# A four-layer decoder trunk: longer block pipelines, with the oldest block's stage first in a step

### Which function is being tuned?

```python
def _run_group(x, c, ...):
    for i in range(4):
        sh1, sc1, g1, sh2, sc2, g2 = _adaln(c, w_ada[i], b_ada[i])       # silu(c) @ w + b
        h = _rmsnorm(x, norm_mix[i]) * (1 + sc1) + sh1
        if i % 2 == 0:      # causal mean over 2, 4, 8, 16 rows minus h, grouped matmul, scale, @ w_out
            out = _pool_mixer(h_ext, ...)
        else:               # u, v = h @ w_in; v = layernorm(v); out = (u * (tril(w_s) @ v + b_s)) @ w_out
            out, v = _gmlp_mixer(h, ...)
        x = x + g1 * out
        h = _rmsnorm(x, norm_ffn[i]) * (1 + sc2) + sh2
        x = x + g2 * ((silu(h @ ffn_w_gate[i]) * (h @ ffn_w_up[i])) @ ffn_w_down[i])
    return _rmsnorm(x, norm_final), ...
```

### What does the change do?

- In a step, the stages are listed from the oldest block to the newest. Each stage is a list of units, and `weave` runs all units of one part before those of the next; the bounds `lo` and `hi` of a part are not used.
- `norm_a` is two parts (eight squares, eight sums), `norm_b` three (root, eight scales, eight shifts).
- Each mixer has one pipeline. That of a gMLP layer holds v, u and the output projection with empty stages (`later`) between them. In all four layers the first gate and up tile (`gates`) is the last stage.
- In a gMLP layer the sample rows of v come before the first prompt tile instead of after the last. In a pooling layer the last tile of a block is mixed at the end of its own block.
- Weight tiles are freed inside the last block's stage. At the start eight modulation tiles (`ada`) are loaded first, and each one used starts a load from a list (`early`); in layer 0 four tiles follow in each of steps 4 to 7.
- A pair of PSUM banks taken at once is in three places taken as two single banks.

```diff
+def weave(parts):
+    for units, n, _, _ in parts:
+        for _ in range(n):
+            next(units, None)

-    def pipeline(stages, i, first=0):
+    def pipeline(stages, i=None, ada_steps=()):
         for step in range(len(order) + len(stages) - 1):
-            if i is not None and step >= first:
-                ada_ahead(i, 2)
-            for k, stage in enumerate(stages):
+            parts = []
+            for k in reversed(range(len(stages))):
                 if 0 <= step - k < len(order):
-                    stage(order[step - k])
+                    parts += stages[k](order[step - k])
+            if step in ada_steps:
+                parts.append((ada_part(i, 4), 4, 0.5, 1.0))
+            weave(parts)

+    def norm_a(key):
+        return lambda b: [(squares(key)(b), 8, 0.0, 0.85), (sums(key)(b), 8, 0.12, 0.95)]
     def norm_b(i, wh):
...
+        return lambda b: [(root(b), 1, 0.0, 0.02), (scaled(b), 8, 0.03, 0.85), (shifted(b), 8, 0.12, 0.95)]

+    def gates(i):
+        def units(b):
+            if b == order[0]:
+                load(("gate", i, 0))
+                load(("up", i, 0))
+            for fc in range(2):
+                p.gate_up(i, 0, 0, fc, b)
+                yield
+        return each(2)(units)

+    before = each(tiles)(fetch)
     for i in range(cfg.DEPTH):
         n1 = [norm_a((i, 0)), norm_b(i, 0)]
-        n2 = [norm_a((i, 1)), norm_b(i, 1)]
+        n2 = [norm_a((i, 1)), norm_b(i, 1), gates(i)]
         if i == 0:
             plan.pool(i)
             p.pool_prep(i)
-            pipeline([xload] + n1 + [pool(i), later, outproj(i)] + n2, i, 6)
+            pipeline([before] + n1 + [pool(i), later, outproj(i)] + n2, i, (4, 5, 6, 7))
         elif i % 2 == 0:
             plan.pool(i)
             p.pool_prep(i)
-            pipeline([before] + n1 + [pool(i), outproj(i)] + n2, i)
+            pipeline([before] + n1 + [pool(i), outproj(i)] + n2)
         else:
             plan.gmlp(i)
             p.gmlp_prep(i)
-            late = []
-            pipeline([before] + n1 + [v_rows(i, late)], i)
-            v_rest(i, late)
-            u(i)
-            pipeline([outproj(i)] + n2, i)
+            pipeline([before] + n1 + [v_rows(i), later, u(i), later, later, outproj(i)] + n2)
         ada_need(i, 5)
         if i == 0:
             p.history()
         before = ffn(i)
-    pipeline([before, norm_a("fin"), final], None)
+    pipeline([before, norm_a("fin"), each(1)(final)])
```

More of the change, by code:

```diff
@@ L122 @@
     xload: Callable = skip
-    norm_a: Callable = skip
-    norm_b: Callable = skip
+    norm_square: Callable = skip
+    norm_sum: Callable = skip
+    norm_rstd: Callable = skip
+    norm_scale: Callable = skip
+    norm_shift: Callable = skip
     pool_prep: Callable = skip
@@ L200, in walk @@
     ada = {"layer": 0, "next": 0}
+    loaded = set()
     def load(tile):
-        plan.get(tile)
-        p.load(tile)
+        if tile not in loaded:
+            loaded.add(tile)
+            plan.get(tile)
+            p.load(tile)
     def free(tile):
         plan.put(tile)
+    early = [("grp", 0, 0)] + [("ada", 0, t) for t in range(8, 12)] + [("out", 0, t) for t in range(4)]
+    early += [("ada", 0, t) for t in range(12, 24)]
     def ada_pop(n=1):
@@ L220, in ada_pop @@
                 p.ada_scale(i, 1)
+            if i == 0 and early:
+                load(early.pop(0))
             ada["layer"], ada["next"] = (i + 1, 0) if t == 23 else (i, t + 1)
@@ L229, in ada_ahead, with ada_part, each, tiles @@
             ada_pop(n)
-    def pipeline(stages, i, first=0):
+    def ada_part(i, n):
+        for _ in range(n):
+            ada_ahead(i, 1)
+            yield
+    def pipeline(stages, i=None, ada_steps=()):
         for step in range(len(order) + len(stages) - 1):
-            if i is not None and step >= first:
-                ada_ahead(i, 2)
-            for k, stage in enumerate(stages):
+            parts = []
+            for k in reversed(range(len(stages))):
                 if 0 <= step - k < len(order):
-                    stage(order[step - k])
+                    parts += stages[k](order[step - k])
+            if step in ada_steps:
+                parts.append((ada_part(i, 4), 4, 0.5, 1.0))
+            weave(parts)
+    def each(n, lo=0.0, hi=1.0):
+        return lambda units: lambda b: [(units(b), n(b) if callable(n) else n, lo, hi)]
+    def tiles(b):
+        return len(cfg.parts(b))
     begun = set()
-    def xload(b):
+    def fetch(b):
         if ("x", b) not in begun:
@@ L246, in xload, with squares, sums, units @@
                 p.xload(tt)
-    def norm_a(key):
-        def stage(b):
+                yield
+    def squares(key):
+        def units(b):
+            if (key, b) not in begun:
+                for c in range(8):
+                    p.norm_square(key, b, c)
+                    yield
+        return units
+    def sums(key):
+        def units(b):
             if (key, b) not in begun:
                 begun.add((key, b))
[L252 to L256, removed]
+                for c in range(8):
+                    p.norm_sum(key, b, c)
+                    yield
+        return units
+    def norm_a(key):
+        return lambda b: [(squares(key)(b), 8, 0.0, 0.85), (sums(key)(b), 8, 0.12, 0.95)]
     def norm_b(i, wh):
-        def stage(b):
+        def root(b):
             ada_need(i, 3 * wh + 1)
-            p.norm_b(i, wh, b)
-        return stage
+            p.norm_rstd((i, wh), b)
+            yield
+        def scaled(b):
+            for c in range(8):
+                p.norm_scale(i, wh, b, c)
+                yield
+        def shifted(b):
+            for c in range(8):
+                p.norm_shift(i, wh, b, c)
+                yield
+        return lambda b: [(root(b), 1, 0.0, 0.02), (scaled(b), 8, 0.03, 0.85), (shifted(b), 8, 0.12, 0.95)]
     def outproj(i):
-        def stage(b):
+        def units(b):
             if b == order[0]:
@@ L269, in stage, with units @@
                     load(("out", i, t))
[L270 to L274, removed]
+            for oc in range(8):
+                p.outproj(i, b, oc)
+                if b == order[-1] and oc % 2:
+                    free(("out", i, oc // 2))
+                yield
+        return each(8)(units)
     def pool(i):
         late = []
-        def stage(b):
+        def units(b):
             if b == order[0]:
-                if i:
-                    load(("grp", i, 0))
+                load(("grp", i, 0))
                 p.pool_weights(i)
-            if cfg.blocks[b].sample:
                 plan.sample_row(i)
                 p.pool_sample(i)
+                yield
             for tt in cfg.tiles(b):
@@ L297, in stage, with v_rows, units @@
                 free(("grp", i, 0))
-        return stage
-    def v_rows(i, late):
-        def stage(b):
+            yield
+        return each(lambda b: tiles(b) + 1)(units)
+    def v_rows(i):
+        late = []
+        def units(b):
+            if b == order[0]:
+                for t in range(4):
+                    load(("v", i, t))
+                plan.v_sample(i)
+                p.v_sample(i)
+                yield
             for tt in cfg.tiles(b):
-                if tt == 0:
-                    for t in range(4):
-                        load(("v", i, t))
                 plan.v(i, tt)
@@ L310, in stage, with units @@
                     p.v_mix(i, late.pop(0))
[L311 to L319, removed]
-    def u(i):
[L322 to L326, removed]
+                yield
+            if b == order[-1]:
+                for t in range(4):
+                    free(("v", i, t))
+                while late:
+                    p.v_mix(i, late.pop(0))
+                    yield
+        return each(lambda b: tiles(b) + 2 * (b == order[-1]))(units)
+    def u(i):
+        def units(b):
+            for oc in range(8):
+                if b == order[0] and oc % 2 == 0:
+                    load(("u", i, oc // 2))
+                p.u_tile(i, oc, b)
+                if b == order[-1] and oc % 2:
+                    free(("u", i, oc // 2))
+                yield
+        return each(8)(units)
     def down(i, gi):
         grp = cfg.ffn_groups[gi]
-        def stage(b):
+        def units(b):
             if b == order[0]:
@@ L335, in stage, with units @@
                     load(("down", i, t))
[L336 to L340, removed]
+            for oc in range(8):
+                p.down(i, gi, b, oc)
+                if b == order[-1] and oc == 7:
+                    for t in grp:
+                        free(("down", i, t))
+                yield
+        return units
+    def gates(i):
+        def units(b):
+            if b == order[0]:
+                load(("gate", i, 0))
+                load(("up", i, 0))
+            for fc in range(2):
+                p.gate_up(i, 0, 0, fc, b)
+                yield
+        return each(2)(units)
     def ffn(i):
@@ L344, in ffn @@
```

(218 more changed lines are left out.)

136 lines of the change are left out of this document (45 added, 91 removed).

### Where does the old version spend its time?

The page is one execution under the profiler, slowest core; times in us unless marked ns, Lnnn a source line. Parts: engine busy times, 40 slices in busy tenths (PEclk is TensorE's granted clock), DMA queues, the critical chain, the costliest instruction groups (busy, mean ns, idle before and its releaser), DMA issues.

```text
span 2980.3 us, 47518 instructions; the slowest of 8 cores (2964.7 to 2980.3 us)
## 1 busy us (share of the span) xinstructions
PE 2679.6 (90%) x16975; PEld 1556.6 (52%) x16975; DVE 1235.8 (41%) x2728; ACT 745.9 (25%) x1460; POOL 212.0 (7%) x273
## 2 busy tenths in 40 slices
PE   3586999999779899999977899999888989999996
PEld 2453555555555455655544455555465545555543
DVE  1655232333674523233366424232476452424245
ACT  2525101111630610110154510101262061010122
POOL 1010101000000000101000000101000000000000
PEclk9697999999989899999988999999998999999985
DMA  9466435444124133444210343435212122321202
GB/s 187 73 93 97 61 53 82 68 64 58 22 30 78 29 57 57 71 79 64 30 23 8 57 73 54 68 57 82 40 23 37 22 38 35 43 37 21 36 23 92
DMA packets 188476, 165.52 MB, mean 56 GB/s; under 512 B 5267, under 2 KB 149067, under 8 KB 188218
## 3 DMA queue, kind: packets, MB, share of 16 engines
q0 software_dynamic: 165200, 137.77, 31.7%
q1 hardware_dynamic: 23050, 24.72, 2.9%
HBM read 291.39 MB, written 10.67 MB: 101 GB/s over the span
## 4 chain that ended last, share of the span: by engine, by line
PE 80%; DVE 6%; ACT 5%; issue 5%; DMA 2%; SPq 2%; DVEq 0%; ACTq 0%; POOL 0%; POOLq 0%
PE ps L960 21%; PE ps L966 21%; PE ps L979 20%; PE ps L948 6%; PE ps L935 4%; PE ps L899 2%; ACT sq L1033 2%; DMA wsl<-w_ada 2%; SPq L1492 1%; PE ps L992 1%; ACT hT L1061 1%; PE ps L802 1%; PE ps L772 1%; DVE small L1328 1%; DVE tmp L1213 1%
## 5 line engine op out<-in xcount | busy, mean ns | idle before, releaser
L960 PE MATMUL ps<-hT,wsl 128*128 128x512 bf16 (+3 forms) x3520 | 691.2, 340 | 0.0
L966 PE MATMUL ps<-hT,wsl 128*128 128x512 bf16 (+3 forms) x3520 | 687.3, 338 | 0.0
L1388 DVE TENSOR_TENSOR wk<-ps,sq 128x512 bf16<-128x512 f32 (+3 forms) x440 | 257.8, 588 | 953.5 <-PE ps L966 942.9
L979 PE MATMUL ps<-wk,wsl 128*128 128x512 bf16 (+3 forms) x3520 | 627.5, 341 | 23.6 <-DVE xT L1228 17.7
L1114 ACT ACTIVATE sq<-ps 128x512 bf16<-128x512 f32 (+3 forms) x440 | 225.4, 515 | 1433.2 <-PE ps L960 1433.1
L1228 DVE SCALAR_TENSOR_TENSOR xT<-ps,mod,xT 128x512 f32<-128x512 f32 (+2 forms) x640 | 405.0, 642 | 332.3 <-PE ps L979 247.2
L979 PEld LDWEIGHTS ps<-wk,wsl 128*128 128x128 bf16 x3520 | 346.3, 99 | 297.4 <-issue 31.6
L966 PEld LDWEIGHTS ps<-hT,wsl 128*128 128x128 bf16 x3520 | 345.1, 98 | 271.4 <-issue 2.4
L960 PEld LDWEIGHTS ps<-hT,wsl 128*128 128x128 bf16 x3520 | 343.4, 98 | 272.5 <-issue 4.6
L1033 ACT ACTIVATE sq<-xT 128x512 bf16<-128x512 f32 (+3 forms) x360 | 167.8, 535 | 445.8 <-PE ps L802 282.5
L948 PE MATMUL ps<-wk,wsl 128*128 128x512 bf16 (+3 forms) x1280 | 232.2, 343 | 8.8 <-DVE xT L1228 6.4
(11 more groups left out here) (99 smaller groups left out, 1191.6 us busy)
## 6 DMA issues: line engine op xcount, KB each, us to landing
wsl<-w_ada POOLq DMA_DIRECT2D x96, 512.0 KB, 11.5
wsl<-ffn_w_gate POOLq DMA_DIRECT2D x44, 512.0 KB, 7.4
wsl<-ffn_w_up POOLq DMA_DIRECT2D x44, 512.0 KB, 8.5
wsl<-ffn_w_down POOLq DMA_DIRECT2D x44, 512.0 KB, 7.7
xT<-xp SPq DMA_DIRECT2D x16, 512.0 KB, 9.7
wsl<-gmlp_w_in POOLq DMA_DIRECT2D x16, 512.0 KB, 10.2
yp<-arena SPq DMA_DIRECT2D x16, 512.0 KB, 2.6
wsl<-pool_w_out POOLq DMA_DIRECT2D x8, 512.0 KB, 7.9
```

The source lines that it names most:

```text
L960: ins = pe.matmul(ps[:, pg, 0:n], wcols(("gate", i, t))[:, k, fc * 128:(fc + 1) * 128], hT[:, k, span(b)], start=k == 0, stop=k == 7)
L966: ins = pe.matmul(ps[:, pu, 0:n], wcols(("up", i, t))[:, k, fc * 128:(fc + 1) * 128], hT[:, k, span(b)], start=k == 0, stop=k == 7)
L979: ins = pe.matmul(ps[:, p, 0:n], wrows(tile)[:, kk % 2, oc * 128:(oc + 1) * 128], wk[:, kk, span(b)], start=kk == 0, stop=kk == nk - 1)
L1388: dve.tensor_tensor(out=wk[:, wc, span(b)], in0=ps[:, banks.place.get(("up", i, t, fc, b), 0), 0:n], in1=sq[:, sq_ring.place.get(("silu", ...
```

### What were the times without the change?

| | before |
|---|---|
| time, median of 3 runs (lowest, highest) | 2982.1 us (2978.57, 3023.35) |
| profiled execution | 2981.87 us |
| span of the slowest core in it | 2980.3 us |
| TensorE (PE) busy | 2679.6 us, 90% |
| VectorE (DVE) busy | 1235.8 us, 41% |
| ScalarE (ACT) busy | 745.9 us, 25% |
| mean granted TensorE clock of the cores | 0.942 to 0.946 of full speed |
| PE's share of the chain that ended last | 80% (DVE 6%, ACT 5%) |

### Did it help?

Run time went up by 8.9%.

| | before | after |
|---|---|---|
| time, median | 2980.4 us (4 runs, 2978.6 to 3023.4) | 3246.4 us (4 runs, 3243.7 to 3247.8) |
| ratio after / before, 95% interval | | 1.0894, 1.0872 to 1.0915 |
| profiled execution | 2981.87 us | 3245.02 us |
| span of the slowest core | 2980.3 us | 3243.5 us |
| PE busy; span less busy | 2679.6; 300.7 us | 2702.2; 541.3 us |

The account below looks back on a forecast made before the run. The prediction took TensorE to bound the kernel, standing in the mixers' norms for ScalarE and VectorE. From 2982 us it added 223 (320 less 65.4 and 31.7), took off 50 and added 20: 3175 us, range 3030 to 3270 for 8 in 10.

Parts of the forecast that it names:

- The chain, 320 us: Norms in the mixers: TensorE stands 10.0 us for scales, shift and squares in 32 steps, 320 us in all.
- What was already paid, 65.4 and 31.7 us: Subtracted from 320 us: existing waits of the sums for squares, 65.4 us, and of pooling's mix for copies, 31.7 us.
- The 2.5 us that the prediction names for one norm before: Kernel before, one norm: only five squares, paced by three buffers, are waited for, some 2.5 us in all.
- What the longer pipelines give back, 50 us: Pipeline ends in the mixers and the start of the loads: an estimated 50 us less.
- the three gains that it named: Chain behind u and v, last norm's tail partly covered by the first gate tile, earlier loads: 50 us together.
- The clock, 20 us: TensorE standing more often may be granted a lower clock: 20 us added.
- The strongest way to the other side, 2880 us: Mixers: VectorE and ScalarE run ahead, older blocks' matmuls cover the chain, about 2880 us; faster by over 2%: chance 0.14.

### Why was the prediction right, and where its sum was off?

The prediction was slower, 3175 us, within 3030 to 3270; measured were 3246.4 us against 2980.4 us, a ratio of 1.0894. Its direction and its mechanism held; one term of its sum, the gain of the longer pipelines, was wrong, and two others were off.

The main cause is the order of the stages in a step. With the oldest block's stage first and run whole, TensorE comes to a norm's sums with the scales, the shifts and the squares still ahead of it on VectorE and ScalarE, and the projection that doesn't depend on them stands behind the sums in TensorE's order. TensorE's waits of the sums for squares rose from 65.4 to 316.0 us. With the order alone turned back in the changed kernel they fell to 50.9 us, and the time fell by 269.8 us, to 2975.2 us. (Waits and shares in this part are read from cores whose traces hold all matmuls; after the change that is core 0, whose span is 259.5 us longer than the one before. By the prediction's sum it would be 192.9 us longer.)

- **The chain, 320 us.** The prediction counted 32 steps of 10.0 us each, from eight scales, a shift and eight squares. Measured were 316.0 us in 47 waits; layer 1 has eight long ones of 7.4 to 12.2 us, 83.1 us where 80 were counted. Part of the agreement is luck. The prediction counted all eight squares as standstill, but as a rule TensorE waits for the first alone: it makes its sums while the other seven go, at their pace, and the trace books that as busy time. So the sums' busy time rose too, by 32.8 us (119.6 to 152.4), and waits and busy time of the sums together rose by 283.4 us where 254.6 (320 less 65.4) were forecast. On the other hand the prediction left out the root ahead of the scales, two instructions of 0.69 and 0.63 us in a step of layer 1 that was followed in the trace, and the loads of ScalarE's tables, which now fall between the Silu of the gate tile and the root. With Square in place of that Silu the waits were 300.1 us, so 15.9 us of the 316.0 are the loads'. The Trainium skill, page "ScalarE activation tables: per-element evaluation and per-set limits", section "What a function is on this engine", has functions of different sets one load of 1283 ns apart; the trace agrees, with a mean of 1283 ns in 42 loads after and 10 before.
- **What was already paid, 65.4 and 31.7 us.** Both were right. The sums' old waits are part of the 316.0 us, and the wait of pooling's mix for ScalarE's copies, 31.7 us before, is gone, because the copies now stand ahead of the shifts on ScalarE. With the newest block first in the changed kernel it was back, with 39.1 us. (The 2.5 us that the prediction names for one norm before is what its last five sums took; TensorE stood for about 1.1 us of that norm's eight sums. No term of the sum rests on it.)
- **What the longer pipelines give back, 50 us: the step that failed.** TensorE's time without work rose by 221.7 us. Of that the sums' waits are +250.6 and the copies -31.7, so that all the rest is +2.8 us where -50 was forecast: 52.8 of the 66.6 us by which the sum fell short. Of the three gains that it named little is left. The waits in and behind u and v fell from 33.0 to 26.7 us, but u now waits 7.3 us for its weights; those for the first tiles of x and the modulation weights fell from 70.2 to 60.4 us, with a new wait of 9.0 us behind the first copies of x; and the first gate tile, which should cover the tail of a norm, itself waits 12.2 us for shifts. New waits came, for the pooled sample rows of the pooling layers (27.6 us, of them 25.5 in one wait; 8.8 before) and for the first gate and up tiles, which come late from HBM in layer 0 (11.3 and 1.9 us); the output and down projections' waits, 32.5 us before and mostly for updates of x, went. With the order turned back, all that the long pipelines, the gate tile and the loads give is 0.25% (0.05% to 0.45%). Two of the three gains do show with the parts of a step mixed: there the waits behind u and v are 14.4 us and those for the first loads 35.8 us.
- **The clock, 20 us.** The mean granted clock fell from 0.942 to 0.904, and TensorE was busy 37.8 us longer for the same matmuls. But 32.8 us of that are the sums, which go at the squares' pace; all other matmuls together took 5.0 us more. In that step of layer 1 the sums ran at 0.50, the lower of the clock's two levels (1.2 GHz), after a standstill of some 9 us: 585 ns each, where one took 377 ns at 1.00 before. The squares come some 530 ns apart, so a faster sum would for the most part have waited longer; the price of the clock alone isn't separated. Inside the FFNs the clock stayed at 1.00 in both.
- **The strongest way to the other side, 2880 us.** It needed VectorE and ScalarE to run ahead under the older blocks' matmuls. In the changed kernel they can't: the root stands behind the oldest stage's Silu on ScalarE, and the scales behind that stage's last product on VectorE (in the same step of layer 1 it was the root that the scales waited for last). With the parts of a step mixed they can: that kernel took 2895.9 us, and no wait for a square was above 3.7 us, though all of them still made 102.2 us. It stood less in other places and ran at a higher granted clock (0.961 on its slowest core, 0.942 before).

What stays open: the order costs 163.9 us in the kernel before and 269.8 us in the changed one. The sums' waits rise by 238.9 and 265.1 us, some 26 us of the difference; TensorE's busy time makes about 38 us of it, and other waits about 44. The copies go in both and explain none of it. In the changed kernel the turned order brings waits of its own, for the pooled sample rows (12.5 to 27.6 us), for the first gate and up tiles (none to 13.2 us) and of the gate tile for shifts (0.6 to 12.2 us); why these arise was not tested.

### What carries over to other kernels?

When in-order engines walk one list of stages, write down for each engine what stands directly ahead of and behind a chain that goes over the other engines: the chain is free only if the busiest engine has independent work between the chain's start and the point where it needs the end. Longer pipelines supply such work, but not by themselves: run part after part they gave 0.25% with the newest block first, the whole change with the oldest first cost 8.9%, and with the parts of a step mixed finely the same stages were 2.9% faster than the kernel before (2895.9 against 2981.9 us, one execution each). The Trainium skill says in "Perfetto Trace Analysis", section "Optimization Strategy", that where the most-contended engine changes over time, interleaving such regimes may improve a kernel; the kernel with the mixed parts agrees, in which the sums behind VectorE's and ScalarE's chain stand between other blocks' matmuls.

### What did the runs show of the hardware?

Moving a Silu between the roots of the norms took ScalarE from 10 table loads to 42, 1283 ns each, 41 us more in all. With Square in place of that Silu the 32 loads went, TensorE's waits for squares fell by 15.9 us, and the kernel took 24.8 us less: there ScalarE was on the chain that TensorE waits for. In the changed kernel with the newest block first ScalarE made 34 loads, TensorE's waits for that Silu were 4.1 us in all, and the kernel was no slower than the one before with its 10. In a step of layer 1 of the changed kernel the switch was no more than the load: at 1122.34 us the Silu ended, at 1122.36 the load began, and the root's first instruction began at 1123.65. The Trainium skill's page "ScalarE: Activation LUTs", section "What ACT_TABLE_LOAD costs", counts a drain of some 1380 ns on top of the load; the trace shows none here, and the measurement decides.

In that step the granted clock of TensorE was 1.00 up to its standstill; after some 9 us without work the eight sums and the first eight matmuls of the projection behind them ran at 0.50, the lower of its two levels (1.2 GHz), and the rest of that projection at 0.99. The weights of the projection's matmuls went in 0.32 us apart at first and 0.16 us apart after that, so this part of the price was about 1.3 us in this step.
